# Separate programs for the head and the tail of a sequence in a hybrid SSD and gMLP layer on eight cores

### Which function is being tuned?

```python
def hybrid_layer(x, c, conv_prev, ssm_prev, ...):
    shift, scale, gate = jnp.split(jax.nn.silu(c) @ w_ada + b_ada, 3, axis=-1)
    h = rms_norm(x, g_pre) * (1 + scale[:, None]) + shift[:, None]
    z, xbc, dt_raw, u, v, gt = jnp.split(h @ w_in, [i1, i2, i3, i4, i5], axis=-1)
    xbc, conv_new = causal_conv(xbc, conv_prev, conv_w, conv_b)      # width 4
    xs, bm, cm = jnp.split(xbc, [...], axis=-1)
    dt, a = jax.nn.softplus(dt_raw + dt_bias), -jnp.exp(a_log)
    y, ssm_new = ssd_scan(xs, dt, a, bm, cm, ssm_prev)   # h = decay * h + state of the chunk
    ssd_out = (y + d_skip[:, None] * xs) * jax.nn.silu(z)
    gmlp_out = jax.nn.silu(gt) * u * gmlp_spatial(layer_norm(v, g_v, beta_v), w_s, b_s)
    mix = jnp.concatenate([ssd_out, gmlp_out], axis=-1) @ w_out
    return x + gate[:, None] * rms_norm(mix, g_post), conv_new, ssm_new, v_n
```

### What does the change do?

The two cores of a pair get lists of steps of their own. `role(nf, nm, LAG, base)` builds the five engines' programs from a list with `nf` supertiles of stream F and `nm` own supertiles; the head is `(0, 18, 2, 0)`, the tail `(18, 14, 6, 4608)`. Both are in one binary, and every engine branches once on the parity of the core.

```diff
-LAG = 2
+FULL = 32
+def roles(split):
+    return [(0, split, 2, 0), (split, FULL - split, 2 * split - FULL + 2, 256 * split)]
+ROLES = roles(18)
...
+    def part1_alone(k):
+        m = k - LAG
+        if m >= nm - 1:
+            return last_of_part1()
+        if m < 0:
+            for w in range(4):
+                add(True, "ws", k, w)
+            return None
+        first = m == nm - 2
...
+        def tile(t):
+            add(True, "g", m, t)
+            add(True, "ge", m, t)
+            if t == 2:
+                conv(5, "sl")
+            conv(t, "xb", "xa")
+            add(True, "u", m, t)
+            add(True, "ue", m, t)
+            conv(t, "tp", "sl")
+
+        add(True, "sq", "M", m + 1)
+        add(True, "rv", "M", m + 1)
+        add(True, "v", m, 0)
+        add(True, "vs", m, 0)
+        add(m > 0, "mx", m - 1, 1)
+        add(m > 0, "me", m - 1, 1)
+        tile(0)
+        add(True, "xs", "M", m + 1)
+        add(True, "vn", m, 0)
+        tile(1)
...
-    for k in range(n + LAG):
-        part1(k)
+    if nf:
+        for k in range(nm + LAG):
+            part1(k)
+    else:
+        for k in range(nm + LAG):
+            part1_alone(k)
...
+                def load_weights():
+                    e.wait_ge(ada_mm, 4)
+                    if nf:
+                        load_x_proj()
+                    for w_, c_, d_ in ((wg, C_G, d_wg), (wv, C_V, d_wv), (wu, C_U, d_wu)):
...
+                    if not nf:
+                        load_x_proj()
...
-                    e.tensor_scalar(out=H[:], in0=H[:], scalar1=flg, scalar2=None, op0=ALU.mult).then_inc(flagged, 1)
...
+        head, tail = (role(*r) for r in ROLES)
+        def by_core(which):
+            def program(e):
+                with e.If(e.partition_id() % 2 == 0):
+                    head[which](e)
+                with e.Else():
+                    tail[which](e)
+            return program
...
+        block.tensor(by_core(0))
...
-        m["xp"] = x_prompt[s, 0:half]
-        m["xc"] = x_prompt[s, hb * half:(hb + 1) * half]
+        m["xq"] = x_prompt[s]
```

More of the change, by code:

```diff
@@ L37, in __getitem__, with make_plan @@
         return self.at[step]
-def make_plan(n):
+def make_plan(nf, nm, LAG):
     plan = []
     def f_ok(s):
-        return 0 <= s < n
+        return 0 <= s < nf
     def m_ok(s):
-        return 0 <= s <= n
+        return 0 <= s <= nm
     def add(ok, *step):
@@ L60, in part1 @@
         m = k - LAG
-        if m >= n - 1:
+        if m >= nm - 1:
             return last_of_part1()
@@ L64, in part1 @@
         conv = f_ok(f)
[L65 to L68, removed]
+        first = k == nm - 2 + LAG
+        g = nf if first else f
+        cv = conv or first
         def ct(i, value=0):
-            t = {1: 4, 3: 5}.get(i) if second else i
-            return t if value else cv and t is not None
+            return i if value else cv
         scan = f_ok(fp)
         ml = m_ok(m)
-        full = 0 <= m < n
+        full = 0 <= m < nm
         mn = m_ok(m + 1)
-        mp1 = 0 <= m - 1 < n
+        mp1 = 0 <= m - 1 < nm
         add(scan, "tf", fp, 0)
@@ L90, in part1 @@
         add(scan, "tf", fp, 1)
-        add(cv, "hc", g)
+        add(cv and g > 0, "hc", g)
         add(ml, "g", m, 0)
@@ L113, in part1 @@
         add(conv or ml, "dp", k)
-        add(k == GATE_AT(n), "gt", 0)
+        add(k == LAG + 1, "gt", 0)
         add(ct(2), "xb", g, ct(2, 1))
@@ L165, in part1, with conv @@
         for w in range(6):
-            add(k == (GATE_AT(n) + 1 + w if n >= 12 else n), "wl", w)
-        add(k == n - 1, "hl", 0)
-        add(LAG > 2 and first, "hl", 1)
+            add(k == LAG + 2 + w, "wl", w)
+        add(k == nm - 3 + LAG, "hl", 0)
+    def part1_alone(k):
+        m = k - LAG
+        if m >= nm - 1:
+            return last_of_part1()
[4 more added lines that the diff above has]
+        first = m == nm - 2
+        def conv(t, *what):
+            for w in what:
+                add(first, w, nf, t)
+        def tile(t):
[17 more added lines that the diff above has]
+        tile(1)
+        add(True, "tr", "M", m + 1, 0)
+        add(True, "ev", "M", m + 1, 0)
+        conv(4, "xb", "xa")
+        add(True, "v", m, 1)
+        conv(4, "tp", "sl")
+        add(True, "tr", "M", m + 1, 1)
+        add(True, "ev", "M", m + 1, 1)
+        add(True, "dt", k)
+        add(True, "dq", k)
+        add(True, "vs", m, 1)
+        add(True, "dp", k)
+        conv(5, "xb", "xa", "tp")
+        tile(2)
+        add(True, "vn", m, 1)
+        add(True, "cu", k)
+        add(True, "ce", k)
+        tile(3)
+        add(k == LAG + 1, "gt", 0)
+        add(True, "mx", m, 0)
+        add(True, "me", m, 0)
+        for w in range(6):
+            add(k == LAG + 2 + w, "wl", w)
+        add(k == nm - 3 + LAG, "hl", 0)
     def last_of_part1():
-        m, k, s = n - 1, n + LAG - 1, n
+        m, k, s = nm - 1, nm - 1 + LAG, nm
         def seq(*steps):
@@ L176, in seq @@
                 add(True, *step)
-        seq(("g", m, 0), ("ge", m, 0), ("mx", m - 1, 1), ("me", m - 1, 1), ("wss",), ("hl", 1), ("hc", n + 1),
+        seq(("g", m, 0), ("ge", m, 0), ("mx", m - 1, 1), ("me", m - 1, 1), ("wss",), ("hl", 1), ("hc", nf + 1),
             ("sq", "M", s), ("v", m, 0), ("rv", "M", s),
@@ L190, in last_of_part1 @@
[L190 to L199, removed]
-    for k in range(n + LAG):
-        part1(k)
+            ("g", s, 0), ("ge", s, 0), ("xb", nf + 1, 0), ("xa", nf + 1, 0), ("vn", s, 0), ("u", s, 0), ("ue", s, 0),
@@ new lines, in last_of_part1 @@
+            ("z", 0, 0), ("ze", 0, 0), ("tp", nf + 1, 0), ("g", s, 1), ("ge", s, 1), ("sl", nf + 1, 0),
+            ("xb", nf + 1, 1), ("xa", nf + 1, 1), ("u", s, 1), ("ue", s, 1), ("z", 0, 1), ("ze", 0, 1), ("tp", nf + 1, 1),
+            ("g", s, 2), ("ge", s, 2), ("xb", nf + 1, 2), ("xa", nf + 1, 2), ("u", s, 2), ("ue", s, 2), ("sl", nf + 1, 1),
+            ("mx", s, 0), ("g", s, 3), ("ge", s, 3), ("tp", nf + 1, 2), ("z", 0, 2), ("ze", 0, 2),
+            ("u", s, 3), ("ue", s, 3), ("me", s, 0), ("z", 0, 3), ("ze", 0, 3), ("sl", nf + 1, 2))
@@ L203, in part2 @@
+    S = "F" if nf else "M"
+    for step in (("sq", S, 0), ("rv", S, 0), ("xs", S, 0), ("tr", S, 0, 0), ("ev", S, 0, 0), ("tr", S, 0, 1), ("ev", S, 0, 1)):
+        add(True, *step)
+    if nf:
[4 more added lines that the diff above has]
+            part1_alone(k)
     def part2(i):
         a, b = i - 1, i - 2
-        cv = 1 <= i <= n
-        zv = 1 <= i <= n
+        cv = 1 <= i <= nm
+        zv = 1 <= i <= nm
         def conv(t, *what):
@@ L209, in conv @@
             for w in what:
-                add(cv and i < n and not (i == 1 and t < 3), w, n + i, t)
+                add(cv and i < nm and not (i == 1 and t < 3), w, nf + i, t)
         def sconv(*ts):
             for t in ts:
-                add(i == n, "xb", 2 * n, t)
-                add(i == n, "xa", 2 * n, t)
-                add(i == n, "tp", 2 * n, t)
+                add(i == nm, "xb", nf + nm, t)
+                add(i == nm, "xa", nf + nm, t)
+                add(i == nm, "tp", nf + nm, t)
@@ L218, in sconv @@
                 if t:
-                    add(i == n, "sl", 2 * n, t - 1)
+                    add(i == nm, "sl", nf + nm, t - 1)
         def half(j, c, t):
-            s_ = 0 <= a < n or (a == n and j == 0)
-            o_ = 0 <= c < n or (c == n and t == 0)
+            s_ = 0 <= a < nm or (a == nm and j == 0)
+            o_ = 0 <= c < nm or (c == nm and t == 0)
             p = 3 * j
@@ L239, in half @@
             add(s_, "mc", a, j)
-            add(j == 1 and i < n, "hc", n + i + 1)
+            add(j == 1 and i < nm, "hc", nf + i + 1)
             conv(p + 1, "xb", "xa")
@@ L245, in half @@
             sconv(*((4, 5) if j == 0 else ()))
-            add(i == n and j == 0, "sl", 2 * n, 5)
+            add(i == nm and j == 0, "sl", nf + nm, 5)
             add(s_, "mz", a, j)
@@ L249, in half @@
             add(s_, "ew", a, j, 0)
-            add(i == n and j == 0, "shd")
+            add(i == nm and j == 0, "shd")
             add(s_, "zs", a, j)
@@ L258, in half @@
             add(o_, "oe", c, t)
-            nxt = (a, 1) if (j == 0 and a < n) else (a + 1, 0)
-            add(s_ and a < n, "m2", *nxt)
+            nxt = (a, 1) if (j == 0 and a < nm) else (a + 1, 0)
+            add(s_ and a < nm, "m2", *nxt)
             conv(p + 1, "sl")
@@ L265, in half @@
             add(s_, "ye", a, j, 0)
-            zs_ = (2 * j, 2 * j + 1) if i < n else (0, 1, 2, 3) if (i == n and j == 0) else (None, None)
+            zs_ = (2 * j, 2 * j + 1) if i < nm else (0, 1, 2, 3) if (i == nm and j == 0) else (None, None)
             conv(p + 2, "xb", "xa")
@@ L278, in half @@
             conv(p + 2, "sl")
-        add(i < n, "hl", i + 1)
+        add(i < nm, "hl", i + 1)
         add(i == 1, "gl", 0)
@@ L284, in tail @@
     def tail():
[L286 to L290, removed]
```

(115 more changed lines are left out.)

2153 lines of the change are left out of this document (1077 added, 1076 removed).

### Where does the old version spend its time?

One profiled execution on the slowest core, in us unless ns is written; L12 is line 12 of the kernel. 1 busy time (PEld: TensorE's weight loads), 2 busy tenths in 40 slices (PEclk: granted clock), 3 DMA queues, 4 the chain that ended last, 5 costly groups with the idle time before them and its releaser, 6 DMA issues.

```text
span 1580.8 us, 34423 instructions; the slowest of 8 cores (1569.7 to 1580.8 us)
## 1 busy us (share of the span) xinstructions
PE 1426.9 (90%) x11958; PEld 1006.6 (64%) x11958; DVE 1017.2 (64%) x2076; ACT 861.0 (54%) x1489; POOL 630.9 (40%) x478
## 2 busy tenths in 40 slices
PE   5677999999999999998877999999999999999775
PEld 2455767777777777776664666666666666666532
DVE  0256757777777777775644666776766667767532
ACT  1245546666656556654533666566666665666531
POOL 0201212222222222222214566666666666666363
PEclk9668999999999999999987999999999999999887
DMA  8995112333343122212225122112221122222012
GB/s 248 195 183 170 67 62 80 101 103 107 108 108 93 71 80 81 81 54 68 67 68 141 68 81 81 67 69 81 81 80 54 69 81 81 81 81 74 28 63 107
DMA packets 75735, 144.82 MB, mean 92 GB/s; under 512 B 9613, under 2 KB 46487, under 8 KB 75567
## 3 DMA queue, kind: packets, MB, share of 16 engines
q1 hardware_dynamic: 55599, 104.31, 19.6%
q0 software_dynamic: 19968, 38.31, 11.1%
HBM read 121.02 MB, written 38.39 MB: 101 GB/s over the span
## 4 chain that ended last, share of the span: by engine, by line
PE 62%; DVE 14%; issue 8%; ACT 7%; POOL 5%; DMA 3%; SPq 0%; DVEq 0%; ACTq 0%; POOLq 0%
PE psX L959 15%; PE psO L1155 15%; PE psG L923 12%; DVE acc L1488 6%; PE psO L982 5%; POOL EW L860 3%; DVE tmpo L1700 3%; ACT EW L1388 2%; DMA wx<-w_in 2%; PE psG L1028 2%; PE psG L1120 2%; ACT L1287 1%; POOL small L875 1%; ACT acc L1259 1%; DVE xs L1419 1%
## 5 line engine op out<-in xcount | busy, mean ns | idle before, releaser
L1488 DVE SCALAR_TENSOR_TENSOR acc<-psX,smallc,acc 128x256 f32<-128x256 f32 (+1 forms) x1092 | 443.4, 472 | 79.9 <-ACT acc L1259 79.9
L959 PE MATMUL psX<-hT,wx 128*128 128x259 bf16 (+1 forms) x2912 | 371.3, 283 | 54.6 <-DVE acc L1488 47.7
L959 PEld LDWEIGHTS psX<-hT,wx 128*128 128x128 bf16 x2912 | 285.1, 101 | 128.6 <-issue 66.8
L1259 ACT ACTIVATE acc<-psX,smallc 128x256 f32<-128x256 f32 (+1 forms) x364 | 198.6, 558 | 221.5 <-PE psX L959 219.9
L860 POOL TENSOR_TENSOR EW<-EW,mCBT 128x1024 bf16<-128x1024 bf16 x66 | 139.6, 2126 | 205.4 <-ACT EW L1388 205.4
L755 POOL TENSOR_TENSOR small<-small,smallc 128x2 f32<-128x2 f32 (+1 forms) x33 | 23.0, 697 | 346.4 <-DVE small L1429 346.4
L923 PE MATMUL psG<-hM,wu 128*128 128x256 bf16 (+1 forms) x1088 | 126.7, 270 | 11.2 <-ACT sgt L1335 6.4
L923 PE MATMUL psG<-hM,wg 128*128 128x256 bf16 (+1 forms) x1088 | 127.2, 271 | 9.7 <-DVE bufC L1533 7.7
L1155 PE MATMUL psO<-wout,gC 128*128 128x512 bf16 x528 | 130.5, 392 | 4.2 <-DVE tmpo L1700 4.2
L923 PE MATMUL psG<-hT,wz 128*128 128x256 bf16 (+1 forms) x1088 | 128.3, 272 | 1.4 <-ACT bufB L1346 1.1
L1281 ACT ACTIVATE bufA<-acc 128x512 bf16<-128x512 f32 (+1 forms) x132 | 81.9, 621 | 84.0 <-DVE acc L1488 83.5
(11 more groups left out here) (183 smaller groups left out, 2255.0 us busy)
## 6 DMA issues: line engine op xcount, KB each, us to landing
xin<-xp SPq DMA_DIRECT2D x32, 512.0 KB, 4.4
xin<-xc SPq DMA_DIRECT2D x32, 512.0 KB, 4.3
res<-xc SPq DMA_DIRECT2D x32, 512.0 KB, 4.5
yc<-res POOLq DMA_DIRECT2D x32, 512.0 KB, 3.9
ada<-w_ada SPq DMA_DIRECT2D x8, 1024.0 KB, 10.4
ht_scr<-hM SPq DMA_DIRECT2D x16, 512.0 KB, 2.8
gc_scr<-bufC SPq DMA_DIRECT2D x16, 512.0 KB, 2.7
hT<-ht_scr SPq DMA_DIRECT2D x16, 512.0 KB, 4.0
```

The source lines that it names most:

```text
L959: r = e.matmul(dst, lhsT=wx[:, kc, (2 * t + c) * 128:(2 * t + c + 1) * 128], rhs=hT[g % 2][:, kc, 4:132] if g == 2 * n else hT[g % 2][:, k ...
L1259: e.activation(out=dst, in_=src, func=AF.Identity, scale=cw[:, i, 3:4], bias=cb[:, i:i + 1]).then_inc(acc_full, 1)
L1488: op = e.scalar_tensor_tensor(out=dst, in0=src, scalar=cw[:, i, k:k + 1], in1=dst, op0=ALU.mult, op1=ALU.add)
```

### How long did it take before?

| | |
|---|---|
| time, median of 3 runs | 1578.1 us (1577.95 to 1578.9) |
| profiled execution: span of its slowest core (core 1, a tail) | 1580.8 us |
| profiled execution: spans of the eight cores | 1569.7 to 1580.8 us |
| mean granted TensorE clock, by core | 0.954 to 0.966 |
| busy on the slowest core: PE, DVE, ACT, POOL | 1426.9, 1017.2, 861.0, 630.9 us |
| chain that ended last: PE, DVE, issue, ACT | 62%, 14%, 8%, 7% |
| HBM read and written | 121.02 and 38.39 MB |

### What happened to the run time?

Change in run time: -2.6%.

The changed kernel takes 1537.2 us (median of 4 runs, 1535.9 to 1542.7) against 1578.0 us; the ratio is 0.9744 with a 95% interval of 0.9724 to 0.9764, so it is faster by 2.6%, 40.8 us. In some executions of an eight-core program one die runs at a lower granted clock and some per cent longer; they are left out of every time, ratio and mean here.

What follows compares the result with a forecast made beforehand. The prediction took the kernel to be bound by TensorE, nearly without gaps in both parts, with the tail setting the end: 1578 - 84 - 82 + 120 = 1532 us; it predicted 1530 us, range 1508 to 1558 us.

Steps and rivals of the forecast that it cites:

- the same three terms: Tail: two part-2 supertiles fewer, -84.4 us; two two-stream iterations fewer, -81.9 us; four iterations of F alone more, +120 us.
- The two saved terms: Tail: two supertiles of part 2 fewer, -84.4 us, and two part-1 iterations with both streams fewer, -81.9 us.
- The mis-sized term: Tail, part 1: four added iterations of stream F alone, 30 us each with 24 us of matmuls, +120 us.
- case for a full clock: Tail: if the clock stays full in iterations of F alone, they may take 25 us each, the kernel 1512 us.
- the step that failed: Heads: eighteen part-1 iterations of M alone at some 27 us, and two more part-2 supertiles, end near 1490 us.
- The prediction's own bound: Heads against tails: the head becomes the later one if an iteration of M alone takes over 29.5 us.
- Its slowest case: Head: M alone stalls PE on GpSimd and ScalarE, an iteration takes 35 us, head ends near 1618 us; slower 0.03.

### Why was the prediction right, and where it was off?

**The main cause.** In part 1 a tail core ran two streams, F, which makes only the state that the tail needs from the first half, and M, the gMLP branch of its own supertiles; part 2 makes the rest. The kernel got 40.8 us faster because the tail cores, which set the end, have less to do by two supertiles of part 2 (-85.2 us) and two part-1 iterations with both streams (-82.9 us), and pay for it with four iterations of stream F alone (+126.7 us). These are differences between the same marks in the two traces, means of the four tails, and with the two small pieces (+1.2 and -0.5 us) they make the whole change of the tails' spans, -40.6 us. The prediction put the same three terms at -84, -82 and +120 us, 1532 us; the time was 1537.2 us, inside the range of 1508 to 1558.

**That the gain is the move of supertiles, not the dropped stream.** The prediction let the tail alone set the end. With both programs but the split left at 16 and 16, the heads ended 190 us early and the kernel was 0.2% faster than before (ratio 0.9979, interval 0.9961 to 0.9997). With 17 supertiles on the head and 15 on the tail it took 1559.1 us. The tails' average went 1572.6, 1555.2, 1535.5 us over the three splits in the profiled executions, -18.6 us a step, and -19.5 over all comparable ones. By the pieces a step saves 42.6 + 41.4 us and pays 63.4, which is -20.6. That the lists of the tails at 16 and 16 are those of before, and the end too within 1 to 4 us, bounds the branch and the second program together with whatever lighter heads free for the tails; the two were not separated.

**The two saved terms.** The periods, 40.9 us for an iteration with both streams and 42.2 us for a supertile of part 2, were read from single steps of the trace before and held after the change to a tenth of a us. TensorE was busy there before the change for 94% and 98% of the time at a granted clock of 1.00, and such stretches could be multiplied out.

**The mis-sized term: stream F alone.** The prediction gave an iteration 30 us, 24 us of matmuls, priced from an early stretch at a clock of 0.61, and some 6 us of waits. It took 31.7 us (126.7 / 4); the four together are 7 us dearer than predicted, which is more than the whole distance from the sum of 1532 us to the time; the two saved terms, 1 us larger each, gave some of it back. The total hides two errors that nearly cancel. In the two middle iterations, of 30.2 to 31.4 us on three of the tails, the matmuls took only 18.8 to 20.2 us, as the clock there was 0.78 and 0.83, while TensorE stood idle for 11 us; 16.7 us of the 22.6 idle us in both, on one of them, were waits for VectorE's conv taps, and the rest were mainly waits of the state's own matmuls, for which the prediction had no term. On the slowest tail it was 33.5 us at a clock of 0.68 and 31.2 us at 0.74. So the sum came out well partly by luck.

The mechanism was the one named, low clock plus waits for the taps, and the runs showed how the two hang together. Between 160 and 250 us the granted clock is 0.67 to 0.84 on the four tails though the DMA engines are nearly idle (a share of 0.09 to 0.11), so it is not the transfers of the kernel's start that lower it but the gaps of the stream itself, as filling them showed: TensorE waits up to 3.2 us for VectorE's taps, then does a tile of 16 matmuls in 3.63 instead of 1.96 us. With 48 matmuls an iteration put into those gaps, which nobody reads, the clock was 0.97 to 1.00, the two middle iterations took 26.5 and 26.4 us instead of 31.2 to 33.5 and 30.2 to 31.2, and the tails ended 9.6 us earlier. With the taps narrowed to 16 columns the same two iterations took 27.0 and 24.4 us, and the tails ended 21 us earlier; the clock rose, with no matmul added, to 0.81 and 0.93. Of the 10.1 us by which the two iterations got shorter on one tail, 5.1 were shorter matmuls and 5.0 less idle time of TensorE, so the taps cost about as much through the clock as by the waits themselves. The prediction's case for a full clock, 25 us an iteration, was near what the filled gaps gave in the middle iterations, but over all four they saved 12.6 us, not the 20 us between its 1532 and 1512 us.

**The heads: the step that failed.** The heads run M alone in part 1. They were put near 1490 us and ended at 1521.8 to 1528.9 us, 1525.3 on average. An iteration of M alone was estimated at 27 us, the busy time of its matmuls with next to no waits. On head core 0 it took 29.0 us, as the distance of two stores shows,

```profile
223.31 0.33 SPq L702 DMA_DIRECT2D ht_scr<-hM  x1
252.28 0.33 SPq L702 DMA_DIRECT2D ht_scr<-hM  x1
```

and the groups of PE between 223 and 513 us, ten such iterations, show in their last column what the busy time left out:

```profile
L984 PE MATMUL psG<-hM,wu 128*128 128x256 bf16 x640 | 76.4, 272 | 10.8 <-ACT EX L1365 10.8
L984 PE MATMUL psG<-hM,wg 128*128 128x256 bf16 x640 | 76.3, 272 | 12.4 <-DVE hM L1542 12.4
...
L997 PE MATMUL psG<-cmB,xs 128*128 128x128 bf16 x160 | 12.2, 219 | 7.1 <-ACT sgt L1400 7.1
...
L1069 PE MATMUL psG<-dtw,cmF 128*128 128x32 f32 x20 | 3.8, 272 | 6.9 <-ACT sgt L1400 6.9
```

These four waits sum to 37.2 us, 3.7 us an iteration. In the part 1 of before, with stream F's matmuls in between, the wg group had no idle time at all. TensorE was busy for 25.2 us of the 29.0, so the matmuls had been put 2 us too high and the waits at nothing. Eighteen iterations 2 us longer are 36 us, the whole miss.

That this one term fills it is in part luck, for the start, which the estimate counted at nothing but a wait for weights, was far off and was made up for elsewhere. On core 0 the first own supertile's store came at 55.5 instead of 142.2 us, but the next three came at 108.3, 150.7 and 194.3 us: 52.9, 42.4 and 43.6 us instead of 29.0, with a granted clock of 0.54 to 0.86 between 50 and 150 us. Of the 42.4 us, 13.5 us are a wait of the dt matmul for the last block of the x projection, which the changed order loads last. From the start to the last but one own store core 0 became 152 us shorter, 20 us more than eighteen iterations of 29.0 us in place of sixteen of 40.9 us give; the stretch between the parts and the end of the kernel together became 17 us longer. The heads were not on the path that set the end, but only just: they average 1525.3, the tails 1535.5 us. The prediction's own bound, heads last from 29.5 us an iteration on, was half a us away, and with the tails 9.6 us faster the heads set the end. (Its slowest case, 35 us an iteration, was added up with 16 iterations, 1618 us; with the 18 of the list it is 1634 us.)

**The range.** Its lower part, down to 1508 us, stood for a full clock in all four iterations, 1512 us. That could not have been reached: the heads, at 1521.8 to 1528.9 us, would have ended the kernel first, as they did with the gaps filled.

### What carries over to other kernels?

Where a core's work is redundant, removing it gives nothing until the work is shared out anew (here the heads ended 190 us early and the kernel 0.2%): price both roles' lists with the periods that the trace shows, and give each step of the split both its saving and its price. A stretch that was measured while another stream filled its gaps cannot be priced by its busy time when it stands alone: on the head that missed 3.7 us of waits in 29, and on the tail TensorE stood idle for 11 of some 31 us and ran at a mixed clock as well. Look at the granted clock in the stretch that most resembles the new one, and price from the measured pace there, waits and clock together.

### What did the runs show of the hardware?

More work on TensorE made a core finish earlier. 192 added matmuls of 256 columns in four iterations, read by nobody, raised the granted clock over 60 us from 0.67-0.84 to 0.97-1.00 and brought the tails' end forward by 9.6 us. The Trainium skill names this trouble in "TensorE: Matmul & The Clock Gate", section "HAM oscillation — how this bites in real kernels", for a kernel that waits for transfers between bursts of matmuls; here the trace shows the same falling back with the DMA engines at a share of 0.10, where the waits, up to 3.2 us each, are for VectorE.
